# Retention scores in four matmuls instead of six, with the two halves of the result added on ScalarE and VectorE

### Which function is being tuned?

```python
def step(state, qkv):                       # q, k: 128 x 256; v: 128 x 512
    qi, ki, vi = qkv
    scores = jnp.einsum('bhnd,bhmd->bhnm', qi, ki) * decay_in      # decay_in: causal, lower triangle
    o = (jnp.einsum('bhnm,bhmv->bhnv', scores, vi)
         + jnp.einsum('bhnd,bhdv->bhnv', qi, state) * decay_q[:, :, None])
    state = (state * decay_chunk[:, None, None]
             + jnp.einsum('bhmd,bhmv->bhdv', ki * decay_k[:, :, None], vi))
    return state, o
```

### Which lines change?

The low part of q lies beside its high part, 1024 elements on. One matmul now takes both as a single operand of 256 columns with the high part of k as weights; its two blocks of 128 result columns are high x high and high x low. A second matmul adds low x high into the first block. With two halves of the contraction that is four matmuls. The scores of a step so take 256 columns in PSUM instead of 128. ScalarE copies the second block to SBUF, scaled; VectorE scales the first block and adds the copy, waits for its own result, and then multiplies it by the mask. Before, scale and mask were one VectorE operation.

```diff
         sc_, e = at("sc" + tag, [P, 2, CHUNK], F32, e)
         scs_, e = at("scs" + tag, [P, 2, 2, CHUNK], F32R, e)
+        scl_, _ = at("scl" + tag, [P, CHUNK], F32, e)
         stt_, e = at("state" + tag, [P, 2, HALF], F32, e + K1)
...
+                out = ps[:, 0, slot * 2 * P:(slot + 1) * 2 * P]
                 for m in range(2):
-                    last = mm3(pe, ps[:, 0, slot * P:(slot + 1) * P], k_(slot, m), q_(slot, m), m == 0, m == 1)
+                    pe.matmul(out.rearrange("p (a c) -> p a c", a=2), k_(slot, m)(HI), qkvs[:, slot, :, m * P:(m + 1) * P],
+                              start=m == 0, stop=False, skip_group_check=True)
+                    last = pe.matmul(out[:, 0:P], k_(slot, m)(LO), q_(slot, m)(HI), start=False, stop=m == 1,
+                                     skip_group_check=True)
                 last.then_inc(sem["sc_ps"], 1)
...
                 slot = r % 2
+                act.wait_ge(sem["sc_ps"], r + 1)
+                if r:
+                    act.wait_ge(sem["sc_mk"], r)
+                act.activation(scl[:, :], ps[:, 0, (2 * slot + 1) * P:(2 * slot + 2) * P], ACT.Copy,
+                               scale=con[:, h + CON["unchunk"]:h + CON["unchunk"] + 1]).then_inc(late_sem("sc_lo"), 1)
                 act.wait_ge(sem["kt_ps"], r + 1)
...
                 if r >= 2:
                     dve.wait_ge(sem["sc_sp"], r - 1)
-                dve.scalar_tensor_tensor(out=sc[:, slot, :], in0=ps[:, 0, slot * P:(slot + 1) * P],
-                                         scalar=con[:, h + CON["unchunk"]:h + CON["unchunk"] + 1], in1=mask[:, :],
-                                         op0=ALU.mult, op1=ALU.mult).then_inc(sem["sc_mk"], 1)
+                dve.wait_ge(*late_count("sc_lo", r + 1))
+                small(dve.scalar_tensor_tensor(out=sc[:, slot, :], in0=ps[:, 0, slot * 2 * P:(2 * slot + 1) * P],
+                                               scalar=con[:, h + CON["unchunk"]:h + CON["unchunk"] + 1], in1=scl[:, :],
+                                               op0=ALU.mult, op1=ALU.add))
+                dve.tensor_tensor(sc[:, slot, :], sc[:, slot, :], mask[:, :], ALU.mult).then_inc(sem["sc_mk"], 1)
```

More of the change, by code:

```diff
@@ L192, in chunk_set @@
         sts_, e = at("state_s" + tag, [P, 2, 2, 2, HALF], F32R, e)
-        return stt_, sts_, ktm_, sc_, scs_, on_
-    state, state_s, ktm, sc, scs, on = chunk_set("", A)
+        return stt_, sts_, ktm_, sc_, scl_, scs_, on_
+    state, state_s, ktm, sc, scl, scs, on = chunk_set("", A)
     tr, _ = at("tr", [P, 4, 4, BC], F32, A21)
@@ L282, in build @@
             "yst0": ("stage_free", 8), "yst1": ("conv_st", 25), "tr_st": ("xt1_f", 8), "h_rs": ("xt1_in", 64),
-            "tr_in0": ("wa_in", 16), "tr_in1": ("wa_hi", 1), "tr_in2": ("wa_lo", 3), "tr_in3": ("ini", 2),
+            "sc_lo": ("alone", 8), "tr_in0": ("wa_in", 16), "tr_in1": ("wa_hi", 1), "tr_in2": ("wa_lo", 3), "tr_in3": ("ini", 2),
             "sg_in1": ("v_evac", 36), "sg_in2": ("gw_sp", 5), "sg_in3": ("gi_evac", 20), "w_hi_a": ("ys_hi", 8),
```

### What does the profiler show before the change?

How to read it: one execution, slowest core, us unless ns; L and a number is a source line. 1 busy time by engine, 2 the same in 40 slices (tenths; PEclk the granted TensorE clock), 3 DMA queues, 4 the chain that set the end, 5 groups by cost and what they waited for, 6 DMA issues and landing times.

```text
span 1988.8 us, 24558 instructions
## 1 busy us (share of the span) xinstructions
PE 1961.3 (99%) x9208; PEld 1639.4 (82%) x9208; DVE 1418.8 (71%) x1621; ACT 934.4 (47%) x1182; POOL 333.9 (17%) x277
## 2 busy tenths in 40 slices
PE   8999999999999999999999999999999999999998
PEld 6888888888888888888888787997888888888887
DVE  7877876776755445667777658658987888776766
ACT  6443353343445555555555443346544544543335
POOL 2000010010392000067775003100000000000000
PEclk9999999999999999999999999999999999999999
DMA  6343554445697443465668555532222222256523
GB/s 259 117 169 137 180 181 157 169 158 179 206 327 281 159 159 127 148 200 173 206 190 256 199 196 194 184 112 84 85 91 78 84 84 84 74 191 234 199 96 132
DMA packets 222205, 325.07 MB, mean 163 GB/s; under 512 B 11824, under 2 KB 150448, under 8 KB 221872
## 3 DMA queue, kind: packets, MB, share of 16 engines
q1 hardware_dynamic: 196800, 232.84, 35.5%
q0 software_dynamic: 22608, 85.99, 11.0%
q10 hardware_dynamic: 2720, 5.24, 0.8%
HBM read 223.36 MB, written 100.66 MB: 163 GB/s over the span
## 4 chain that ended last, share of the span: by engine, by line
PE 83%; DVE 9%; ACT 3%; DMA 2%; issue 2%; POOL 1%; ACTq 0%; SPq 0%; DVEq 0%; POOLq 0%
PE ps L346 27%; PE ps L348 27%; PE ps L347 27%; DVE ws L329 1%; DMA stg<-scr_y 1%; DMA raw<-scr_q 1%; PE ps L1219 1%; POOL qkvs L949 1%; POOL state_s L955 1%; DVE ysr L2415 0%; DVE wx L2155 0%; POOL ws L968 0%; DVE wsr L2408 0%; ACT ri L1648 0%; DVE th L2337 0%
## 5 line engine op out<-in xcount | busy, mean ns | idle before, releaser
L1501 ACT ACTIVATE wx<-raw 128x1024 fp32r<-128x1024 f32 (+1 forms) x152 | 137.3, 905 | 252.3 <-DVE raw L2131 131.4
L346 PE MATMUL ps<-xs,wx 128*128 128x512 f32 x612 | 239.1, 391 | 2.1 <-DVE xs L2578 1.6
L348 PE MATMUL ps<-xs,wx 128*128 128x512 f32 x612 | 238.3, 389 | 0.0
L347 PE MATMUL ps<-xs,wx 128*128 128x512 f32 x612 | 238.2, 389 | 0.0
L2155 DVE TENSOR_TENSOR wx<-raw,wx 128x1024 fp32r<-128x1024 f32 (+1 forms) x152 | 158.9, 1047 | 30.4 <-ACT wx L1501 30.2
L346 PE MATMUL ps<-sc,wx 128*128 128x512 f32 x448 | 174.4, 389 | 0.0
L348 PE MATMUL ps<-sc,wx 128*128 128x512 f32 x448 | 174.3, 389 | 0.0
L347 PE MATMUL ps<-sc,wx 128*128 128x512 f32 x448 | 174.3, 389 | 0.0
L1536 ACT ACTIVATE ub<-ps 128x512 f32<-128x512 f32 x112 | 66.9, 597 | 159.1 <-PE ps L348 156.4
L346 PEld LDWEIGHTS ps<-xs,wx 128*128 128x128 f32 x612 | 114.9, 188 | 28.4 <-issue 2.7
L348 PEld LDWEIGHTS ps<-xs,wx 128*128 128x128 f32 x612 | 114.9, 188 | 24.1
(11 more groups left out here) (289 smaller groups left out, 4849.2 us busy)
## 6 DMA issues: line engine op xcount, KB each, us to landing
raw<-w_in SPq DMA_DIRECT2D x80, 512.0 KB, 5.5
scr<-ost POOLq DMA_DIRECT2D x32, 1024.0 KB, 5.2
raw<-w_up SPq DMA_DIRECT2D x44, 512.0 KB, 4.2
tq<-w_down SPq DMA_DIRECT2D x88, 128.0 KB, 2.7
scr_t<-tq POOLq DMA_DIRECT2D x22, 512.0 KB, 3.2
scr_h<-vt POOLq DMA_DIRECT2D x11, 1024.0 KB, 4.3
tr<-w_ret_o SPq DMA_DIRECT2D x64, 128.0 KB, 3.9
scr_q<-tr POOLq DMA_DIRECT2D x16, 512.0 KB, 5.2
```

What stands on the lines that cost most here:

```text
L346: pe.matmul(out, w(HI), x(HI), start=first, stop=False, skip_group_check=True)
L347: pe.matmul(out, w(HI), x(LO), start=False, stop=False, skip_group_check=True)
L348: return pe.matmul(out, w(LO), x(HI), start=False, stop=last, skip_group_check=True)
L1501: act.activation(dst, src, ACT.Copy).then_inc(sem["f_hi"], 1)
```

### How fast was the old version?

| what | before |
|---|---|
| time, median of 3 | 1991.19 us |
| span of the profiled execution | 1988.8 us |
| TensorE (PE) busy | 1961.3 us, 99% |
| VectorE (DVE) busy | 1418.8 us, 71% |
| ScalarE (ACT) busy | 934.4 us, 47% |
| GpSimd (POOL) busy | 333.9 us, 17% |
| chain that ended last | PE 83%, DVE 9%, ACT 3%, DMA 2%, issue 2%, POOL 1% |

### What happened to the run time?

The kernel now needs 1.4% more time.

With the change the kernel takes 2018.33 us (median of 4 runs, 2016.52 to 2021.61) against 1990.52 us before (median of 4): ratio 1.0143, 95% interval 1.0129 to 1.0158, or 27.8 us slower. The profiled execution's span grew from 1988.8 to 2014.9 us.

The account below looks back on a forecast made before the run. TensorE bounds the kernel now; a new loop through the other engines, 8.3 us a step against 7.46, would bind some five steps per head. Per head 5 x 0.83 less 0.5 is 3.7 us, four make 15: 2006 us, range 1990 to 2020.

Parts of the forecast that it names:

- the hold falls on the chain every time: VectorE's mask product, held by GpSimd's 2.4 us state subtraction each time, ends about 3.7 us after the state update's end.
- TensorE's wait for the low part of k: Ahead of the state update TensorE would wait about 1 us, in some five steps of each head's eight.
- The saving on TensorE: Score matmuls: four take about 0.45 us instead of 0.67 for six, removing 0.22 us in each of 32 steps, 7 us.
- the sum over a head: Retention loop: 5 x 0.83 us lost less about 0.5 saved is 3.7 us per head, 15 us for four heads.
- The strongest way to the other side: Mask product not held, loop about 6.7 us, below TensorE's step, 7 us kept: 1984 us; chance of over 0.2% faster 0.13.

### Why was the prediction right in kind and too small in size?

The forecast was 2006 us, slower by about 15 us, within 1990 to 2020; measured were 2018.33 us, slower by 27.8 (1.0143, interval 1.0129 to 1.0158).

**The main cause** is a VectorE operation that is held by a GpSimd operation. The new mask product reads two SBUF tensors, the sum and the mask. In a typical step it starts about 0.7 us into GpSimd's 2.4 us state subtraction and ends 0.16 us after that does: 1.84 us in the median, 0.29 when free. Everything behind it in VectorE's program, the low part of k among it, waits for it, and TensorE waits for that. With the sum written to PSUM, and so one of the two inputs taken from there, nothing else changed, the product took 0.29 us in all 32 steps and the kernel 1994.43 us: 23.9 of the 27.8 us go with the hold. The Trainium skill says so too, SBUF — State Buffer, "Who interferes with whom": a VectorE `tensor_tensor` with both inputs in SBUF contends with GpSimd's reads, and whoever issues first keeps the other out for the whole instruction. This case's trace agrees: 1.84 us against 0.29, with the end 0.16 us behind GpSimd's.

**That the hold falls on the chain every time** was forecast from the order on ScalarE, and holds in all 28 steps that have a state subtraction before them; the first step of each head has none, and there the product took 0.29 us in three heads and 0.73 in the first, behind another GpSimd operation. The copy of the second block stands behind the 1.06 us state copy, and the end of that state copy also starts GpSimd. The forecast had the product end 3.7 us after the state update's end; in one step of the trace after it is 3.72 us (943.52 to 947.24). From there to the end of the next update it had 4.3 us, or 4.9 with one more product; measured were 4.15 and 4.81 us. With ScalarE's copy moved ahead of the state copy, product and operands unchanged, the product took 0.29 us in the median and the kernel 1993.01 us. So the late copy and the two SBUF inputs are both needed for the loss; to take away either gives nearly all of it back.

**TensorE's wait for the low part of k** was forecast at about 1 us in some five steps of each head, which would be 20 us in all. The trace after has 19.6 us, but that the sums agree is luck: it has 25 waits instead of 20, nearly one in each of the 28 steps with a state update, about 0.8 us each. The longest of a head, 1.5 us in three of the four, lies in its second step, the shortest one of before.

**The saving on TensorE** was forecast at 0.22 us in each of 32 steps, 7 us. With the four matmuls alone the kernel took 1985.29 us against 1990.69, so it is worth 5.4 us. A full step fell by 0.24 us, 7.46 to 7.22, but not every step: the two short ones of a head stayed at 6.1 and 6.6 us. In the changed kernel most of this saving isn't seen, since TensorE waits in those steps: with six matmuls and the new chain it took 2019.67 us, and waited 12.9 us for the low part of k instead of 19.6.

**The step that failed is the sum over a head**: in five of its eight steps the loop over the other engines was to be 0.83 us longer than TensorE's step, the three others were to save about 0.5 us together, which is 3.7 us for each head and 15 us for four. The third head grew by 6.0 us, 57.4 to 63.4, and the loop by 24.5. (A step is measured here as the interval between VectorE's first score operations of two successive steps; a head's steps are its chunks 0 to 7.) The forecast didn't name its five steps; the five intervals from chunk 2 to chunk 7 grew by 3.9 us (37.3 to 41.2), where 5 x 0.83 is 4.15, so that size was right. The three others then were to save 0.5 us together and lost 2.1. Above all, the short interval from chunk 1 to chunk 2, in which TensorE has no product with the state and which took only 6.08 us before, is one of these three. The loop over the other engines isn't shorter there: it took 7.87 us, 1.79 us more, about 7 us over four heads (1.45 to 1.80 each). The interval from chunk 0 to chunk 1 grew by 0.5 us, and only the one from chunk 7 to the next head fell, by 0.2.

**What lay beside the hold** wasn't priced apart. The kernel whose product reads PSUM and is never held still took 9.1 us more than the one with the four matmuls alone (1994.43 less 1985.29). The two differ in ScalarE's copy, VectorE's wait for it and the second VectorE operation. Without the copy and its wait, the second operation left in, the kernel took 1984.84 us, so the 9.1 us need the copy; how they divide between its 0.35 us on ScalarE, the wait and the longer chain on VectorE isn't shown. In the traces TensorE's waits grew beside it, for GpSimd's low parts of q and k from 1.5 to 5.3 us and for ScalarE's normalised output from 0.6 to 3.0 us. Putting the copy early doesn't remove all of it: that kernel was 1.0 us slower than the one before (1993.01 against 1991.96), where the four matmuls alone were 5.4 us faster, and in its profiled execution about 1.6 us of this is a stretch behind the loop in which TensorE's granted clock was 0.50 after 1.83 us of idle time. The three parts add up to the measured loss: 5.4 us gained on TensorE, 9.1 lost with the copy, 23.9 by the hold, 27.6 in all. They are differences between the same four kernels and so must add up; the split between the last two belongs to this order of taking them away.

The strongest way to the other side, the product not held and TensorE's saving kept for 1984 us, was 10 us too low even on its own terms: with the product not held the kernel took 1994.43 us.

### What carries over to other kernels?

The mask product, a VectorE operation with two SBUF inputs, took 0.29 us beside an idle GpSimd and 1.84 us behind the start of its subtraction. So before adding such an operation look at which of VectorE's operations are already held in the trace, and ask whether the new one lands in the same shadow and who waits behind it. When an operation is added at the head of an engine's step, draw the loop from that engine's last operation of one step through the others to its first of the next, and compare it with each kind of step, the shortest first. Putting an intermediate result into PSUM, or moving a copy ahead of one that starts GpSimd, is a small edit that undid the hold here: 23.9 and 25 us less.

### What did the runs show of the hardware?

The addition, which reads one operand from PSUM and one from SBUF, wasn't held: it took 0.35 us from 945.00 in the trace after, within GpSimd's subtraction (944.69 to 947.08), and 0.35 us in all 32 steps. GpSimd didn't pay for VectorE's waiting: its subtraction took 2.38 to 2.41 us with the held product beside it, and 2.39 to 2.42 us with the product that reads PSUM. A hold also hides a late start: where ScalarE's copy came 1 us later still, behind a 1.04 us weight copy, the mask product was 0.92 us long instead of 1.85, and ended in the same place. The changed kernel's timeline, two such steps:

```profile
961.78 1.85 DVE L2438 TENSOR_TENSOR sc<-sc,mask 128x128 f32<-128x128 f32 x1
...
971.19 0.92 DVE L2438 TENSOR_TENSOR sc<-sc,mask 128x128 f32<-128x128 f32 x1
```

This is why the intervals between the first VectorE operations of successive steps alternate between 8.8 and 7.6 us in the later chunks of the third head, though the ends of the products lie more evenly: the first operation of a step moves, the end of the product doesn't.
